# A two-layer fp32 encoder step: stacked sample tile, paired last tiles, 64-byte places and a new first load order in the projections

## The chip, the core and the metric

The kernel runs on one core of one Trainium2 chip. The metric is the device time of one execution in microseconds (us); the profile is one execution on the same core. All data is fp32; every matmul takes fp32r operands.

## What is computed

One inference step of a two-layer encoder, for a prompt of 1024 frames and a sample of 64 next frames that share all weights. Layer 0 projects its input into the parts of a gated MLP and of a windowed attention, and joins both by an output projection; layer 1 projects into the parts of a sparse attention that ranks keys by an indexer. After each mixer, and after each squared-ReLU MLP, comes a layer norm of `ALPHA * x + y`.

```
def ab_mixer(h, ...):
    u, va, qb, kb, vb = jnp.split(h @ w_in, AB_SPLITS, axis=-1)
    u = jax.nn.gelu(u)
    va = layer_norm(jax.nn.gelu(va), a_ln_g, a_ln_b)
    ...
    y = jnp.concatenate([a_out, b_out], axis=-1) @ w_out

def c_mixer(h, ...):
    qb, kb, vb, qib, kib, wi = jnp.split(h @ w_in, C_SPLITS, axis=-1)
    ...
    y = o.reshape(bsz, t, C_OUT) @ w_out

x = layer_norm(ALPHA * x + y, ln1_g[layer], ln1_b[layer])
x = layer_norm(ALPHA * x + sq_relu_mlp(x, ff_w1[layer], ff_w2[layer]), ln2_g[layer], ln2_b[layer])
```

D_MODEL is 1024, the MLP's width 4096, the input projections have 1792 and 1860 columns, the output projections 1024.

## The kernel before

The 1088 rows are nine tiles: tiles 0 to 7 of 128 prompt rows, and tile 8 (`SAMPLE`) of the 64 sample rows. Each fp32 operand is split into a high fp32r part and the rest (`hi`, `lo`), and each product is three matmuls per k-tile of 128: x_hi by w_hi (L294), x_hi by w_lo (L295) and x_lo by w_hi (L296), with the 128 (or 64) rows as the stationary operand and up to 512 weight columns moving. There are eight k-tiles, so a tile of one chunk of columns is 24 matmuls into one PSUM bank.

The stages follow each other: input projection of layer 0 (`block_ab_in`, four chunks j of 512, 512, 512 and 256 columns), its mixer, output projection and first norm (`block_layer`, two chunks of 512), MLP, input projection of layer 1 (`block_c_in`, chunks of 324, 512, 512, 512), its mixer, output projection, MLP.

`Stream` (L224) brings the weights of the projections in pieces, a quarter q of the k-tiles (two of eight) by the chunk's columns, 512 KB for 512 columns. Each piece passes four hands. SP loads it into one of two raw places; the load of piece n waits until the low part of piece n-2 is made (L253 to L254). ACT makes the high part (L270), once its slot, one of five, is free: the quarter of the chunk before that lay there must have been used by the last tile (`used`, counted after each of the first three quarters of tile 8, or `done` for the fourth; L264 to L269). DVE makes the low part (L275). PE waits for the low part in tile 0 of the chunk alone. Of the next chunk's pieces one can thus be made ahead, and the other three only while tile 8 of the chunk before runs.

PE takes the tiles of a chunk one after the other, each with all four quarters (`product`, L282). What each engine does is a written-out sequence. In `block_ab_in` ACT does gelu of a tile for the first two chunks (L471), DVE the rotary products (`rope`, L374) for the others, and the splits of the next chunk's pieces stand between the work for tile 7 and the work for tile 8, on ACT as on DVE:

```
if t == NT - 1:
    for n in st.next_pieces(j):
        st.split_hi(act, n)
if j < 2:
    g, r = j * NT + t, rows(t)
    act.wait_ge(done, g + 1)
    ...
```

`block_c_in` and the output projection do the same (rope on DVE; `add_resid`, L1151, on DVE). In chunk 1 of `block_c_in` each tile is followed by matmuls of the key ranking (`beside(t)`), whose results ACT (L1365) and DVE (L1383, L1403, L1409) take, and chunk 2 runs beside a bisection in which ACT and DVE alternate (L1450, L1458 to L1464). The banks are eight in `block_ab_in` and four in `block_c_in`.

At the program's start SP loads x tile 0, four weight pieces, the rope table and the norm's vectors, and only then x tiles 1 to 8, with two raw places for x (L417). SBUF places are rounded up to 32 bytes.

Of the kernel before, what the change touches and what calls it, by code (L numbers as in the profile page):

```python
# [24 lines left out]
ALU = mybir.AluOpType  # L25
# [95 lines left out]

KEY_QUADS = [range(s0, min(s0 + 4, KEY_SLOTS)) for s0 in range(0, KEY_SLOTS, 4)]
# [10 lines left out]
class Room:  # L133
# [16 lines left out]
def encoder(nc, aps):  # L150


    with ExitStack() as ctx:
# [23 lines left out]
        xt_hi = split.take("xt_hi", [P, KT, TOK], F32R)  # L177
        xt_lo = split.take("xt_lo", [P, KT, TOK], F32R)

        top_at = (nc.sbuf_usable_end - 4 * (sum(IDX_WIDTH) + 8 * RING + 2 * 8)) // 32 * 32  # L180
# [10 lines left out]
        w1_at = (split.end - 2 * 4 * KT * FC) // 32 * 32  # L191
# [6 lines left out]
        block_ab_in(nc, aps, split.from_here("ab_in_"), keep_b.from_here("ab_in_"), A, xt_hi, xt_lo, va, kb, vb, ident, ident_r, mhalf, ps)  # L198
        block_ab_mixer(nc, aps, split.from_here("ab_mix_"), A, va, kb, vb, ident, early_0, ps)

        block_layer(nc, aps, base.from_here("layer0_"), split.from_here("layer0w_"), 0, aps["x"], aps["ab_w_out"], A,
                    xt_hi, xt_lo, ident, mhalf, x2_stored, early_0, ps, early_c)
        block_c_in(nc, aps, Room(nc, "c_in_", split.at, rank0_at), Room(nc, "c_in_scratch_", act_at, act_at + 4 * NT * D),
                   A, xt_hi, xt_lo, kc, vc, ki, qi, wi, idx, top8, bits, ident_r, x2_stored, early_c, ps)
        block_c_mixer(nc, Room(nc, "c_mix_", max(keep_b.at, keep_c.at), top_at - piece), A, kc, vc, ki, qi, wi, idx, top8, bits,
                      ident, ident_r, early_1, ps)
        block_layer(nc, aps, base.from_here("layer1_"), split.from_here("layer1w_"), 1, aps["x2"], aps["c_w_out"], A,
                    xt_hi, xt_lo, ident, mhalf, y_stored, early_1, ps)
# [15 lines left out]
class Stream:  # L224
# [33 lines left out]
    def split_hi(self, act, n):  # L258
        w = self.chunks[n // 4][1]
        if n < self.n_early:  # L260
# [21 lines left out]
    def product(self, pe, out, t, j, xt_hi, xt_lo):  # L282

        a, b = tok(t)
        w = self.chunks[j][1]
        for q in range(4):
            n = 4 * j + q
            if t == 0:
                pe.wait_ge(self.lo_made, n + 1)
            s = n % W_SLOTS  # L290
            for k in range(QUARTER):
                kk = QUARTER * q + k
                first, last = kk == 0, kk == KT - 1
                pe.matmul(out[0:b - a, 0:w], xt_hi[:, kk, a:b], self.hi[:, s, k, 0:w], start=first, stop=False)  # L294
                pe.matmul(out[0:b - a, 0:w], xt_hi[:, kk, a:b], self.lo[:, s, k, 0:w], start=False, stop=False)  # L295
                mm = pe.matmul(out[0:b - a, 0:w], xt_lo[:, kk, a:b], self.hi[:, s, k, 0:w], start=False, stop=last)  # L296
            if t == NT - 1 and q < 3:
                mm.then_inc(self.used, 1)
        mm.then_inc(self.done, 1)
# [84 lines left out]
def block_ab_in(nc, aps, room, x_room, A, xt_hi, xt_lo, va, kb, vb, ident, ident_r, mhalf, ps):  # L384
# [4 lines left out]
    with ExitStack() as s:  # L389
# [3 lines left out]
        st = Stream(nc, c, tag, room, aps["ab_w_in"], chunks, done)  # L393
        ln = Norm(nc, c, tag, room, "a_ln", A_WIDTH, aps["a_ln_g"], aps["a_ln_b"])
        xr = x_room.take("xt_raw", [P, 2, KT, P], F32)
        table = room.take("rope_table", [P, NT, P], F32)
        tmp = room.take("rope_tmp", [P, 2, 2, 8, HD], F32)
        x_arrived = [c(nc.semaphore(tag + f"x_arrived{i}")) for i in range(2)]
# [13 lines left out]
        def _(sp):  # L412
            def load_x(t):
                a, b = tok(t)
                if t >= 2:
                    sp.wait_ge(x_lo, t - 1)
                sp.dma_start(xr[:, t % 2, :, 0:b - a], xT[:, :, a:b]).then_inc(x_arrived[t % 2], 16)  # L417


            load_x(0)  # L420
            for n in range(4):
                st.load(sp, n)
            sp.dma_start(table[:, 0:NP_TILES], aps["rope"][0:SEQ].rearrange("(t p) c -> p t c", p=P)).then_inc(table_arrived, 16)
            sp.dma_start(table[0:DEC, SAMPLE], aps["rope"][SEQ:TOK]).then_inc(table_arrived, 16)
            ln.load(sp)
            for t in range(1, NT):
                load_x(t)
            for n in range(4, st.n):
                st.load(sp, n)
# [15 lines left out]
        def _(act):  # L445
# [3 lines left out]
            def x_high(t):  # L449
                a, b = tok(t)  # L450
                act.wait_ge(x_arrived[t % 2], 16 * (t // 2 + 1))
                act.copy(xt_hi[:, :, a:b], xr[:, t % 2, :, 0:b - a]).then_inc(x_hi, 1)

            x_high(0)
            for n in range(4):
                st.split_hi(act, n)
            x_high(1)
            for j in range(len(chunks)):
                for t in range(NT):
                    if j == 0 and t + 2 < NT:  # L460
                        x_high(t + 2)
                    if j == 0 and t == NT - 2:
# [4 lines left out]
                    if j < 2:  # L467
                        g, r = j * NT + t, rows(t)
                        act.wait_ge(done, g + 1)
                        out = A[0:r, t, 0:A_WIDTH] if j == 0 else va[0:r, t]  # L470
                        act.activation(out, banks[g % 8][0:r], ACT.Gelu_apprx_tanh).then_inc(evac_act, 1)  # L471
# [6 lines left out]
        def _(dve):  # L478
# [7 lines left out]
            def x_low(t):  # L486
                a, b = tok(t)
                dve.wait_ge(x_hi, t + 1)
                dve.tensor_tensor(xt_lo[:, :, a:b], xr[:, t % 2, :, 0:b - a], xt_hi[:, :, a:b],
# [3 lines left out]
            for n in range(4):  # L493
                st.split_lo(dve, n)
            for t in range(1, NT):
                x_low(t)
            st.split_lo(dve, 4)
            dve.wait_ge(table_arrived, 32)
            for j in range(len(chunks)):
                for t in range(NT):  # L500
                    g, r = j * NT + t, rows(t)
                    turn = tmp[0:r, g % 2]
                    if t == NT - 1:
                        for n in st.next_pieces(j):
                            st.split_lo(dve, n)
                    if j == 1:
# [1828 lines left out]
```

## Time and profile before

| what | value |
|---|---|
| time, median of 3 runs | 2733.34 us (2730.18 to 2734.15) |
| time of the profiled execution | 2730.42 us |
| its span, first to last instruction | 2728.7 us |
| mean granted TensorE clock | 0.977 |
| PE busy | 2599.6 us, 95% of the span |
| DVE, ACT, POOL busy | 1441.3, 990.4, 195.7 us |
| input projection of layer 0 | 0 to 198 us, PE busy 180.21 us |
| output projection and norm of layer 0 | 297 to 425 us, PE busy 125.89 us |
| input projection of layer 1 | 1204 to 1416 us, PE busy 196.72 us |
| output projection and norm of layer 1 | 1824 to 1955 us, PE busy 125.13 us |

The profile gives, for each engine, how long it was busy and for whom it waited. A timeline row has the start, the duration, the engine, the source line, the operation with its tiles, and in brackets the idle time before it with what ended that. Matmuls overlap their neighbours, so a matmul's cost is read from start to start, not from its duration.

### The profile page before, as it was taken

What the parts mean: (1) busy time and instruction counts of PE and PEld (TensorE: products, weight loads), DVE (VectorE), ACT (ScalarE), POOL (GpSimd) and SP (SyncE); (2) the same over time, 40 slices, a digit from 0 to 9 for tenths busy, and PEclk for the clock granted to TensorE, in tenths of its full rate; (3) what the DMA queues carried; (4) which work ended last, traced back from release to release, by engine and by line L of the source; (5) the groups of instructions that cost most, each with busy time, mean ns of one, the idle gap of its engine ahead of it and who ended that gap; (6) DMA issues with size and microseconds to landing.
All of it is one profiled execution on the core that took longest, in us unless ns stands there. A gap on an engine that the chain in (4) does not pass through costs nothing. (4 is left out here: it accounts for less than half of the span.)

```text
span 2728.7 us, 36418 instructions
## 1 busy us (share of the span) xinstructions
PE 2599.6 (95%) x14188; PEld 2285.4 (84%) x14188; DVE 1441.3 (53%) x2748; ACT 990.4 (36%) x1890; POOL 195.7 (7%) x170
## 2 busy tenths in 40 slices
PE   7999999999999999989988998889999999999997
PEld 6777789998989999868666888777898989989896
DVE  2435364444444444475667789963634444443446
ACT  3206334232322223222667655562532322223132
POOL 0300031000000000130013000000300000000004
PEclk9999899999999999989988998999999999999999
DMA  4110311110101011121110000012110101011011
GB/s 135 51 28 16 110 41 62 47 46 31 61 31 61 31 52 41 43 99 32 34 50 1 1 1 1 9 55 95 56 47 31 61 31 61 31 31 61 31 47 66
DMA packets 81279, 124.25 MB, mean 46 GB/s; under 512 B 6224, under 2 KB 54736, under 8 KB 81168
## 3 DMA queue, kind: packets, MB, share of 16 engines
q1 hardware_dynamic: 81168, 122.74, 13.7%
q8 instruction: 74, 1.21, 0.2%
q14 instruction: 37, 0.30, 0.0%
HBM read 110.98 MB, written 11.75 MB: 45 GB/s over the span
## 5 line engine op out<-in xcount | busy, mean ns | idle before, releaser
L1222 PE MATMUL psum<-xt_hi,layer_w_hi 128*128 128x384 f32 (+1 forms) x1536 | 506.1, 329 | 3.2 <-DVE xt_lo L853 3.2
L1224 PE MATMUL psum<-xt_hi,layer_w_lo 128*128 128x384 f32 (+1 forms) x1536 | 505.8, 329 | 0.0
L1223 PE MATMUL psum<-xt_lo,layer_w_hi 128*128 128x384 f32 (+1 forms) x1536 | 505.6, 329 | 0.0
L1137 DVE TENSOR_TENSOR act<-psum,act 128x512 f32<-128x512 f32 x540 | 367.6, 689 | 256.0 <-PE psum L1260 253.1
L1258 PE MATMUL psum<-layer_w_hi,layer_h_split 128*128 128x512 f32 x1024 | 400.0, 391 | 2.8 <-DVE layer_h_split L1125 1.6
L1259 PE MATMUL psum<-layer_w_lo,layer_h_split 128*128 128x512 f32 x1024 | 399.3, 390 | 0.0
L1260 PE MATMUL psum<-layer_w_hi,layer_h_split 128*128 128x512 f32 x1024 | 399.1, 390 | 0.0
L1222 PEld LDWEIGHTS psum<-xt_hi,layer_w_hi 128*128 128x128 f32 x1536 | 289.0, 188 | 4.7 <-DVE xt_lo L853 3.5
L1223 PEld LDWEIGHTS psum<-xt_lo,layer_w_hi 128*128 128x128 f32 x1536 | 288.9, 188 | 1.3
L1224 PEld LDWEIGHTS psum<-xt_hi,layer_w_lo 128*128 128x128 f32 x1536 | 289.0, 188 | 0.0
L1125 DVE TENSOR_TENSOR layer_h_split<-layer_h_raw,layer_h_split 128x384 fp32r<-128x384 f32 (+1 forms) x192 | 98.3, 512 | 353.3 <-ACT layer_h_split L1038 353.3
L1013 ACT CAST layer_w_hi<-layer_w_raw 128x2048 fp32r<-128x2048 f32 x30 | 57.2, 1906 | 595.1 <-PE psum L1262 595.1
L1034 ACT ACTIVATE layer_h_raw<-psum 128x384 f32<-128x384 f32 (+1 forms) x192 | 90.8, 473 | 415.4 <-PE psum L1224 411.6
L1258 PEld LDWEIGHTS psum<-layer_w_hi,layer_h_split 128*128 128x128 f32 x1024 | 192.2, 188 | 43.9 <-issue 2.4
L1260 PEld LDWEIGHTS psum<-layer_w_hi,layer_h_split 128*128 128x128 f32 x1024 | 192.2, 188 | 40.7
L1259 PEld LDWEIGHTS psum<-layer_w_lo,layer_h_split 128*128 128x128 f32 x1024 | 192.3, 188 | 39.1
L2233 PE MATMUL psum<-c_v,c_mix_probs_T 128*128 128x64 f32 (+2 forms) x1248 | 164.6, 277 | 0.0
L342 POOL TENSOR_TENSOR layer_ln_rstd<-layer_ln_var,minus_half 128x1 f32<-128x1 f32 (+1 forms) x36 | 38.1, 1059 | 1761.1 <-DVE layer_ln_var L337 1761.1
L2233 PEld LDWEIGHTS psum<-c_v,c_mix_probs_T 128*128 128x128 f32 (+2 forms) x1248 | 153.4, 194 | 3.4 <-issue 0.2
L2020 ACT ACTIVATE c_mix_probs<-c_mix_scores,c_mix_minus_max 128x128 f32<-128x128 f32 (+8 forms) x144 | 108.9, 756 | 42.1 <-DVE c_mix_minus_max L2092 41.9
L294 PE MATMUL psum<-c_in_w_hi,xt_hi 128*128 128x512 f32 (+3 forms) x288 | 109.5, 380 | 14.1 <-DVE c_in_w_lo L275 14.0
L294 PE MATMUL psum<-ab_in_w_hi,xt_hi 128*128 128x512 f32 (+3 forms) x288 | 106.7, 370 | 15.8 <-DVE ab_in_w_lo L275 12.1
(234 smaller groups left out, 4195.3 us busy)
## 6 DMA issues: line engine op xcount, KB each, us to landing
layer_w_raw<-in_ff_w SPq DMA_DIRECT2D x64, 1024.0 KB, 6.3
ab_in_w_raw<-in_ab_w_in SPq DMA_DIRECT2D x12, 512.0 KB, 4.1
c_in_w_raw<-in_c_w_in SPq DMA_DIRECT2D x12, 512.0 KB, 3.9
ab_in_xt_raw<-in_xT SPq DMA_DIRECT2D x8, 512.0 KB, 4.3
layer_resid<-in_x SPq DMA_DIRECT2D x16, 256.0 KB, 2.7
x_scratch<-act SPq DMA_DIRECT2D x8, 512.0 KB, 2.6
layer_resid<-x_scratch SPq DMA_DIRECT2D x16, 256.0 KB, 2.7
out_y_prompt<-act SPq DMA_DIRECT2D x8, 512.0 KB, 2.6
```

Of the source, the lines that this page charges most:

```text
L294: pe.matmul(out[0:b - a, 0:w], xt_hi[:, kk, a:b], self.hi[:, s, k, 0:w], start=first, stop=False)
L1034: act.activation(raw, banks[g % 3][:, 0:b - a], ACT.Relu).then_inc(relu_done, 1)
L1125: dve.tensor_tensor(h_lo(buf, f, a, b), raw[:, 0:b - a], h_hi(buf, f, a, b), ALU.subtract).then_inc(h_lo_made, 1)
L1137: dve.tensor_tensor(acc, banks[4 + g % 4][0:r], acc, ALU.add).then_inc(y_read, 1)
L1222: pe.matmul(out, w1_hi[:, k, w], xt_hi[:, k, a:b], start=(k == 0), stop=False)
L1223: pe.matmul(out, w1_hi[:, k, w], xt_lo[:, k, a:b], start=False, stop=False)
L1224: mm = pe.matmul(out, w1_lo[:, k, w], xt_hi[:, k, a:b], start=False, stop=(k == KT - 1))
L1258: pe.matmul(out, h_hi(hb, f, a, b), high, start=(n == 0), stop=False)
L1259: pe.matmul(out, h_hi(hb, f, a, b), low, start=False, stop=False)
L1260: mm = pe.matmul(out, h_lo(hb, f, a, b), high, start=False, stop=end)
L2020: act.activation(E[0:r, x % 2, 0:nk], S[0:r, x % 2, 0:nk], ACT.Exp, bias=nm[0:r, p % 2, h:h + 1], scale=-1.0, accum_out=rs[0:r, p % 2, h:h ...
L2233: mm = pe.matmul(banks[6 + b][0:r, o:o + HD], pT[0:w, x % 2, kb, 0:r], vc[0:w, slot0(t) + kb, kv * HD:(kv + 1) * HD], start=(kb == 0), sto ...
```

## The change

Four things.

1. The sample tile is stacked. Its high and low parts lie side by side as one stationary of 128 rows, so that a k-tile takes two matmuls (stacked by w_hi, high by w_lo) in place of three: 96 fewer in the 12 chunks. Rows 64 to 127 of the bank then hold the product of the low part, and DVE adds them to the upper rows: a copy and an add (`Fold`) in the 8 chunks of the input projections, one more add in `add_resid` for the 4 of the output projections.
2. In every chunk of the input projections, and in the first of each output projection, the last two tiles run as a pair, quarter by quarter (`LAST_TWO`, `together`). In the first chunk of all, tiles 0 and 1 do too.
3. All SBUF places are rounded to 64 bytes, and x's splits are laid out anew; `w2_lo` moves, and with it the place of its first split on DVE.
4. In the first stage x has four raw places, the first two weight pieces two places of their own, and the loads come as x0, w0, x1, w1, w2, w3, x2 to x8, w4, the norm's vectors, the rope table.

```diff
+LAST_TWO = [[t] for t in range(NT - 2)] + [range(NT - 2, NT)]
...
-        self.at += -(-size // 32) * 32
+        self.at += -(-size // 64) * 64
...
-    def product(self, pe, out, t, j, xt_hi, xt_lo):
+    def product(self, pe, tiles, j, xt, ready):
         w = self.chunks[j][1]
         for q in range(4):
             n = 4 * j + q
+            for t, out in tiles:
+                a, b = tok(t)
+                r = b - a
+                if q == 0:
+                    ready(t)
+                if t == 0:
+                    pe.wait_ge(self.lo_made, n + 1)
+                for k in range(QUARTER):
...
+                    if t < SAMPLE:
+                        pe.matmul(out[0:r, 0:w], xt.high(kk, t), w_hi, start=first, stop=False)
+                        pe.matmul(out[0:r, 0:w], xt.high(kk, t), w_lo, start=False, stop=False)
+                        mm = pe.matmul(out[0:r, 0:w], xt.low(kk, t), w_hi, start=False, stop=last)
+                    else:
+                        if not last:
+                            pe.matmul(out[0:2 * r, 0:w], xt.sample(kk), w_hi, start=first, stop=False)
+                        mm = pe.matmul(out[0:r, 0:w], xt.high(kk, t), w_lo, start=False, stop=False)
+                        if last:
+                            mm = pe.matmul(out[0:2 * r, 0:w], xt.sample(kk), w_hi, start=False, stop=True)
+                if t == NT - 1 and q < 3:
+                    mm.then_inc(self.used, 1)
+                if q == 3:
+                    mm.then_inc(self.done, 1)
...
+class Fold:
...
+    def add(self, dve, out, bank):
+        self.n += 1
+        dve.tensor_copy(out, bank[DEC:2 * DEC, 0:out.shape[1]]).then_inc(self.low_copied, 1)
+        dve.wait_ge(self.low_copied, self.n)
+        dve.tensor_tensor(out, bank[0:DEC, 0:out.shape[1]], out, ALU.add).then_inc(self.folded, 1)
...
             load_x(0)
-            for n in range(4):
+            load_first(0)
+            load_x(1)
+            load_first(1)
+            for n in (2, 3):
                 st.load(sp, n)
...
+                for tiles in [range(0, 2)] + LAST_TWO[2:] if j == 0 else LAST_TWO:
+                    st.product(pe, [(t, banks[(j * NT + t) % 8]) for t in tiles], j, xt, ready)
...
+                if t == SAMPLE:
+                    added.then_inc(high_added, 1)
+                    dve.wait_ge(high_added, j + 1)
+                    added = dve.tensor_tensor(out, bank[DEC:2 * DEC], out, ALU.add)
...
-                    if group == ("x1", 2 * (NT - 2) + 1):
-                        w2_low(dve, 0)
...
+                if i == 0:
+                    ln1.wait_done(dve, NT - 1)
+                    w2_low(dve, 0)
...
+                for tiles in LAST_TWO:
+                    st.product(pe, [(t, banks[(j * NT + t) % 4]) for t in tiles], j, xt, ready)
                     if j == 1:
-                        beside(t)
+                        for t in tiles:
+                            beside(t)
```

The order on SP at the program's start, before (`xt_raw` are the raw places of x, `w_raw` those of the weights):

```order
L417 DMA ab_in_xt_raw<-in_xT 128x8x128
L255 DMA ab_in_w_raw<-in_ab_w_in 128x2x512 x4
L423 DMA ab_in_rope_table<-in_rope 128x8x128
L424 DMA ab_in_rope_table<-in_rope 64x128
L323 DMA ab_in_a_ln_g<-in_a_ln_g 128x512
L324 DMA ab_in_a_ln_b<-in_a_ln_b 128x512
L417 DMA ab_in_xt_raw<-in_xT 128x8x128 x7
```

and with the change (places named `act` are borrowed from the activations' buffer):

```order
L475 DMA ab_in_xt_raw<-in_xT 128x8x128
L478 DMA act<-in_ab_w_in 128x2x512
L475 DMA ab_in_xt_raw<-in_xT 128x8x128
L478 DMA act<-in_ab_w_in 128x2x512
L276 DMA ab_in_w_raw<-in_ab_w_in 128x2x512 x2
L475 DMA act<-in_xT 128x8x128 x2
L475 DMA ab_in_xt_raw<-in_xT 128x8x128 x2
```

Tile 1 of x moved from behind all four weight pieces, the table and the vectors to behind the first piece.

PE at the end of chunk 0 of `block_ab_in`, before: the last k-tile of tile 7, then the first of tile 8.

```order
L294 MATMUL psum<-ab_in_w_hi,xt_hi 128x512
L295 MATMUL psum<-ab_in_w_lo,xt_hi 128x512
L296 MATMUL psum<-ab_in_w_hi,xt_lo 128x512
L294 MATMUL psum<-ab_in_w_hi,xt_hi 64x512
L295 MATMUL psum<-ab_in_w_lo,xt_hi 64x512
L296 MATMUL psum<-ab_in_w_hi,xt_lo 64x512
```

With the change, from the second k-tile of a quarter of tile 7 through tile 8's same quarter to tile 7's next one:

```order
L323 MATMUL psum<-ab_in_w_hi,xt_hi 128x512
L324 MATMUL psum<-ab_in_w_lo,xt_hi 128x512
L325 MATMUL psum<-ab_in_w_hi,xt_lo 128x512
L328 MATMUL psum<-ab_in_w_hi,xt_lo 128x512
L329 MATMUL psum<-ab_in_w_lo,xt_lo 64x512
L328 MATMUL psum<-ab_in_w_hi,xt_lo 128x512
L329 MATMUL psum<-ab_in_w_lo,xt_lo 64x512
L323 MATMUL psum<-ab_in_w_hi,xt_hi 128x512
```

Three quarters of tile 8 moved ahead of the last quarter of tile 7.

ACT at the same place, before: gelu of tile 7, the high parts of the next four pieces, gelu of tile 8.

```order
L471 ACTIVATE act<-psum 128x512
L270 CAST ab_in_w_hi<-ab_in_w_raw 128x1024 x4
L471 ACTIVATE act<-psum 64x512
```

With the change (gelu of tiles 5 to 7, then the pieces):

```order
L543 ACTIVATE act<-psum 128x512 x3
L293 CAST ab_in_w_hi<-ab_in_w_raw 128x1024 x4
L543 ACTIVATE act<-ab_in_rope_tmp 64x512
```

Tile 7's gelu stands ahead of the casts as before; tile 8's reads the folded sum.

## Rows read from the trace of the kernel before

**Rows 1.** The page: busy us, share of the span and instructions of each engine.

```profile
PE 2599.6 (95%) x14188; PEld 2285.4 (84%) x14188; DVE 1441.3 (53%) x2748; ACT 990.4 (36%) x1890; POOL 195.7 (7%) x170
```

**Rows 2.** Waits of PE: for whom, us in total, times, longest.

```profile
PE psum L294 <- DVE ab_in_w_lo L275: 12.1, 5, 9.0
```

**Rows 3.** Timeline of PE at the program's start.

```profile
9.03 0.77 PE L294 MATMUL psum<-ab_in_w_hi,xt_hi 128*128 128x512 f32 x1 [9.03 <-DVE ab_in_w_lo L275]
...
24.12 0.50 PE L294 MATMUL psum<-ab_in_w_hi,xt_hi 128*128 128x512 f32 x1 [3.70 <-DVE xt_lo L489]
...
31.32 0.39 PE L294 MATMUL psum<-ab_in_w_hi,xt_hi 128*128 128x512 f32 x1
```

**Rows 4.** Timeline of ACT at the program's start.

```profile
6.57 1.05 ACT L270 CAST ab_in_w_hi<-ab_in_w_raw 128x1024 fp32r<-128x1024 f32 x1 [0.31 <-DMA ab_in_w_raw<-in_ab_w_in]
7.88 1.05 ACT L270 CAST ab_in_w_hi<-ab_in_w_raw 128x1024 fp32r<-128x1024 f32 x1 [0.25 <-DMA ab_in_w_raw<-in_ab_w_in]
...
21.76 1.04 ACT L452 CAST xt_hi<-ab_in_xt_raw 128x1024 fp32r<-128x1024 f32 x1 [4.31 <-DMA ab_in_xt_raw<-in_xT]
```

**Rows 5.** Timelines of PE and ACT around the end of chunk 0, block_ab_in.

```profile
58.52 0.39 PE L294 MATMUL psum<-ab_in_w_hi,xt_hi 128*128 128x512 f32 x1
...
63.96 0.40 PE L294 MATMUL psum<-ab_in_w_hi,xt_hi 128*64 128x512 f32 x1
...
69.48 0.39 PE L294 MATMUL psum<-ab_in_w_hi,xt_hi 128*128 128x512 f32 x1
...
74.03 0.50 PE L294 MATMUL psum<-ab_in_w_hi,xt_hi 128*128 128x512 f32 x1 [0.30 <-DVE ab_in_w_lo L275]
...
64.16 0.60 ACT L471 ACTIVATE act<-psum 128x512 f32<-128x512 f32 x1 [3.91 <-PE psum L296]
65.60 1.05 ACT L270 CAST ab_in_w_hi<-ab_in_w_raw 128x1024 fp32r<-128x1024 f32 x1 [0.84 <-PE psum L296]
```

**Rows 6.** Timelines of ACT, DVE and PE at the ends of the other chunks.

```profile
115.28 1.06 ACT L270 CAST ab_in_w_hi<-ab_in_w_raw 128x1024 fp32r<-128x1024 f32 x1
...
163.39 0.69 DVE L379 TENSOR_TENSOR ab_in_rope_tmp<-psum,ab_in_rope_table 128x512 f32<-128x512 f32 x1 [3.36 <-PE psum L296]
...
165.79 0.69 DVE L275 TENSOR_TENSOR ab_in_w_lo<-ab_in_w_raw,ab_in_w_hi 128x512 fp32r<-128x512 f32 x1 [0.31 <-ACT ab_in_w_hi L270]
...
355.74 1.23 DVE L275 TENSOR_TENSOR layer0w_w_lo<-layer0w_w_raw,layer0w_w_hi 128x1024 fp32r<-128x1024 f32 x1 [1.76 <-ACT layer0w_w_hi L270]
...
1240.13 2.36 DVE L275 TENSOR_TENSOR c_in_w_lo<-c_in_w_raw,c_in_w_hi 128x1024 fp32r<-128x1024 f32 x2 [0.34 <-ACT c_in_w_hi L270]
...
1247.47 0.50 PE L294 MATMUL psum<-c_in_w_hi,xt_hi 128*128 128x512 f32 x1 [1.75 <-DVE c_in_w_lo L275]
...
1301.48 2.34 DVE L275 TENSOR_TENSOR c_in_w_lo<-c_in_w_raw,c_in_w_hi 128x1024 fp32r<-128x1024 f32 x2
...
1361.94 0.79 PE L294 MATMUL psum<-c_in_w_hi,xt_hi 128*128 128x512 f32 x1 [6.60 <-DVE c_in_w_lo L275]
...
1885.54 2.36 DVE L275 TENSOR_TENSOR layer1w_w_lo<-layer1w_w_raw,layer1w_w_hi 128x1024 fp32r<-128x1024 f32 x2 [2.04 <-ACT layer1w_w_hi L270]
```

**Rows 7.** All instructions of one line: an add on DVE with 64 rows.

```profile
L1135 DVE TENSOR_TENSOR act<-psum,act x60: 692/694/695, 488.9 to 2715.9; 64x512 f32<-64x512 f32 x60
```

**Rows 8.** Windows: length, busy of PE (x), PEld, DVE, ACT, POOL, granted clock, DMA, GB/s.

```profile
9.03:14.30 5.27, 5.27 (x12) 3.77 (x12) 1.83 (x2) 1.04 (x1) 0.00 (x0) 1.00 0.69 183
1830.90:1833.50 2.60, 0.31 (x2) 0.00 (x0) 1.06 (x1) 1.87 (x2) 0.00 (x0) 1.00 0.35 133
1834.00:1837.50 3.50, 3.50 (x10) 2.70 (x10) 0.98 (x1) 0.00 (x0) 0.00 (x0) 0.53 0.70 198
1248.50:1252.00 3.50, 3.50 (x17) 2.90 (x16) 3.36 (x10) 0.79 (x1) 0.00 (x0) 1.00 0.81 230
```

**Rows 9.** Timeline of PE in the first product of the MLP of layer 0.

```profile
419.87 0.34 PE L1222 MATMUL psum<-xt_hi,layer_w_hi 128*128 128x384 f32 x1
...
422.87 0.34 PE L1224 MATMUL psum<-xt_hi,layer_w_lo 128*128 128x384 f32 x1
```

More of the change, by code:

```diff
@@ L176, in encoder @@
         split = Room(nc, "", max(keep_b.at, keep_c.at))
[L177 to L180 removed]
+        wide = split.from_here("layer_")
+        xt, xw = Split(split, SEQ), Split(wide, TOK)
+        top_at = (nc.sbuf_usable_end - 4 * (sum(IDX_WIDTH) + 8 * RING + 2 * 8)) // 64 * 64
         top = Room(nc, "c_", top_at)
@@ L185, in encoder @@
         bits = top.take("threshold_bits", [P, len(BISECTED)], I32)
-        w1_at = (split.end - 2 * 4 * KT * FC) // 32 * 32
+        w1_at = (split.end - 2 * 4 * KT * FC) // 64 * 64
         piece = 4 * QUARTER * COLS
@@ L259, in split_hi @@
         w = self.chunks[n // 4][1]
-        if n < self.n_early:
+        if n < self.n_early and isinstance(self.early_arrived, list):
+            act.wait_ge(self.early_arrived[n], 16)
+        elif n < self.n_early:
             act.wait_ge(self.early_arrived, 16 * self.n_early)
@@ L287, in product @@
             n = 4 * j + q
-            if t == 0:
-                pe.wait_ge(self.lo_made, n + 1)
             s = n % W_SLOTS
[L291 to L296, printed above, removed]
@@ L468, in _ @@
                         g, r = j * NT + t, rows(t)
-                        act.wait_ge(done, g + 1)
                         out = A[0:r, t, 0:A_WIDTH] if j == 0 else va[0:r, t]
-                        act.activation(out, banks[g % 8][0:r], ACT.Gelu_apprx_tanh).then_inc(evac_act, 1)
+                        if t < SAMPLE:
+                            act.wait_ge(done, g + 1)
+                            src = banks[g % 8][0:r]
+                        else:
+                            act.wait_ge(fold.folded, j + 1)
+                            src = other(g, COLS)
+                        act.activation(out, src, ACT.Gelu_apprx_tanh).then_inc(evac_act, 1)
                     if j == 1 and t >= 1:
@@ L505, in _ @@
                             st.split_lo(dve, n)
+                    if t == SAMPLE:
+                        dve.wait_ge(done, g + 1)
+                        if j >= 2:
+                            dve.wait_ge(evac_act, 2 * NT)
+                            dve.wait_ge(evac_dve, g - 2 * NT)
+                        fold.add(dve, other(g, chunks[j][1]), banks[g % 8])
+                        dve.wait_ge(fold.folded, j + 1)
                     if j == 1:
@@ L534, in _, with ready @@
             for j in range(len(chunks)):
-                for t in range(NT):
-                    g = j * NT + t
+                def ready(t):
                     if j == 0:
                         pe.wait_ge(x_lo, t + 1)
-                    before = g - 8
+                    before = j * NT + t - 8
                     if before >= 0:
@@ L1293, in _, with ready @@
                     _, j, t = group
-                    pe.wait_ge(freed, max(k - 7, number[("mix", 2 * t + 1)] + 1 if j == 0 else 0))
-                    st.product(pe, banks[bank_number(group)], t, j, xt_hi, xt_lo)
+                    def ready(t):
+                        k = number[("out", j, t)]
+                        pe.wait_ge(freed, max(k - 7, number[("mix", 2 * t + 1)] + 1 if j == 0 else 0))
+                    together = [t]
+                    if j == 0 and t >= NT - 2:
+                        together = [NT - 2, NT - 1] if t == NT - 2 else []
+                    if together:
+                        st.product(pe, [(t, banks[bank_number(("out", j, t))]) for t in together], j, xw, ready)
                 else:
@@ L1559, in block_c_in @@
         tmp = room.take("rope_tmp", [P, 2, 8, HD], F32)
+        whole, fold = A[0:DEC, SAMPLE, COLS:D], Fold(nc, c, tag)
         over = scratch.from_here(tag)
@@ L1699, in _ @@
                         dve.wait_ge(read, g)
+                    if t == SAMPLE:
+                        fold.add(dve, whole[:, 0:chunks[j][1]], banks[g % 4])
+                        dve.wait_ge(fold.folded, j + 1)
+                        bank = whole
                     if j == 0:
@@ L1781, in _, with ready @@
             for j in range(len(chunks)):
-                for t in range(NT):
+                def ready(t):
                     g = j * NT + t
```

143 lines of the change are left out of this document (87 added, 56 removed).

## The prediction

> **What bounds the kernel now.** The page says that PE is busy 95% of the span [rows 1], so I read for two things: how much PE work the change removes, and what PE waits for where that work was. The list of PE's waits has at its head, among those that the change can reach, the low part of a weight piece in the input projection of layer 0 [rows 2]; the timelines then show where. At the start the first matmul begins at 9.03 us, and tile 1, which waited 3.70 us for x, at 24.12; tile 2 starts at 31.32 [rows 3]. At the end of a chunk a full tile takes 63.96 - 58.52 = 5.44 us (0.227 per matmul), the sample tile 5.52 (0.230), and in the next chunk's first tile PE meets a piece that is not ready [rows 5]. In layer 1's input projection that wait is once 6.60 us [rows 6]. So the sample tile's matmuls are not simply removable time: behind them the next pieces are made.
>
> **The change part by part.**
>
> *Start.* ACT's rows show pieces landing 7.88 - 6.57 = 1.31 us apart while the queue is full, and x tile 1 not before 21.76 [rows 4]. In the new order x1 is the third load and the four pieces and x2 are among the first seven, so by that spacing x1 lands near 8, w3 near 13, x2 near 15. Each needs 2.3 us more in ACT and DVE, and the first two tiles take each piece twice, so I expect no PE wait: the first 12 matmuls at 5.27 / 12 = 0.43 us as now, though that window shows no lower clock [rows 8], the other 36 at 0.23. Tile 2 then starts at 9.03 + 12 x 0.43 + 36 x 0.23 = 22.7 in place of 31.32: **-8.7**. If x1 or a piece is 2.7 us late it is -6, at best -9.5.
>
> *Fewer matmuls.* 96 are dropped: 80 of 512 columns at 0.23, 8 of 324 and 8 of 256 at, by columns, 0.15 and 0.12, in all 20.6 us. This is a saving only where PE does not arrive at a piece that is late anyway, which the next part takes chunk by chunk.
>
> *The pair, at the chunk ends.* Before, tile 7 ended 5.44 after its start T and the pair's work at T + 10.96. Now three quarters of the sample tile (12 matmuls, 2.76 us) stand ahead of tile 7's last quarter: tile 7 ends at T + 8.20, the pair at T + 9.12. The slots come free much earlier. But ACT and DVE run in their written order, and there the work on tile 7's bank still stands ahead of the next chunk's splits. Gelu of tile 7 started at 64.16, right behind its product, and the split behind it at 65.60 after 0.84 idle [rows 5]. Tile 7 ends 2.76 later, so the gelu does, and the split comes 2.76 - 0.84 = +1.9 later. From there all is a chain: split, low part, next load of the raw place, split, low part, PE in the fourth quarter. PE, 10.96 - 9.12 = 1.84 earlier at the place, waits longer there and resumes later. The same reckoning, 2.76 less the idle time ahead of the split, elsewhere [rows 6]: chunk 1 to 2, no idle at 115.28: +2.8. Chunk 2 to 3, 0.31: +2.4. Layer 0's output projection, 1.76: +1.0; layer 1's, 2.04: +0.7. Layer 1's input projection, chunk 0 to 1 (324 columns, by columns 12 x 0.15 = 1.8 in place of 2.76), 0.34: +1.4. Chunk 1 to 2: the ranking matmuls of tile 7, which came right after it at T + 5.44, now come after the pair at T + 9.12, and their consumers on ACT and DVE run without a gap up to the split at 1301.48: +3.7. Behind it come the bisection steps, which alternate between ACT and DVE through the whole chunk up to the 6.60 us wait at 1361.94; I take them as the bound there, so they carry the lateness on and add the fold on DVE, which stands ahead of them. A fold is a copy and an add of 64 rows by 512: 694 ns each [rows 7], with the gap between them 1.5: +1.5.
>
> *The ends without a next piece.* Layer 1's input projection: -1.84 of matmuls, then rope of tile 7 comes later (from 163.39 with 0.31 idle before 165.79 it takes 2.1 [rows 6]), less the 0.92 of the last sample quarter, +1.2, and the fold +1.5: +0.9. Layer 0's, half as wide: +0.5. The second chunk of each output projection has no pair: -1.84, and one add of 0.7: -1.1, twice. The second-product split that is moved behind the first piece's work costs nothing: it is wanted only after a whole further first product, and SP's later load of the piece behind it has that same cover.
>
> *Clock.* A wait of some 2.5 us is followed by 3.5 us at a granted clock of 0.53, which is the 1.2 GHz level, in [rows 8] (1830.9 to 1837.5): 3.5 x 0.47 = 1.65 us lost. Behind the 3.70 us wait at the start the stretch of tile 1 took 7.20 us in place of 5.44, 1.76 lost [rows 3]. Behind the 1.75 us wait at 1247.47 the clock stayed 1.00 [rows 6, 8]. The new waits, two in a chunk's first tile, are some 2.7 to 3.5 us for the longer one at six of the chunk ends (1.84 saved, plus the shift, less what the second quarter already waits). That lies between rows of both kinds: 0 to 6 x 1.7 = 10. I take three of six: **+5**.
>
> *64-byte places.* In the MLP's first product 17 matmuls of 384 columns took 422.87 - 419.87 = 3.00, 0.1765 each [rows 9]; its weights lay, by the offsets, 32 off a 64-byte place. The 512-column matmuls, whose operands already lay on one, take 0.227, so 128 columns fewer at full clock (0.0533) would be 0.1737. The excess of 2.8 ns on 16 x 4 x 8 x 3 x 2 = 3072 such matmuls is 9 us at most. Nothing ties it to the place; the DVE and ACT splits have no row that does either. Taken: 0, bound -9.
>
> *Sum.* -8.7 + 1.9 + 2.8 + 2.4 + 0.5 + 1.0 + 0.7 - 2.2 + 1.4 + 3.7 + 1.5 + 0.9 = +5.9; with the clock +10.9 on the profiled 2730.42: 2741.3. The median of the runs shown stands 2.9 above that execution, so **2744** against 2733.34.
>
> The Trainium skill (TensorE: Matmul & The Clock Gate, "Wait — 56ns, not 53.3ns?") gives a warm matmul of 512 columns 215.7 ns from start to start; by it the dropped 80 would be worth an estimated 1.1 us less. The rows of this case have 227 to 230, and they decide.
>
> **The rivals.** What a run can tell from no change is about 0.2%, 5.5 us.
>
> *Pieces do come early (faster).* If the work on tile 7 does not hold the splits back, because the scheduler's order or a wait that I misread lets them start at the first freed slot (T + 2.28), the chain ends before PE wants the fourth quarter. Then the chunk ends cost nothing, the dropped matmuls' 20.6 count in good part, and the start's 8.7 stays: -13 to -25, 2708 to 2720. For it: the slots are freed 4.5 us earlier. Against it: gelu stands ahead of the four casts in the order of the change, and had ended 0.84 before the cast in [rows 5]. It decides at 2.76 against that idle time. 13%.
>
> *Held, at full clock.* The same edges without half clock: +6, 2739 (half of it above 5.5, half below). 28%.
>
> *The places speed up the first product.* -9 on top of the forecast or of the former: 2730 to 2738, about the same. 11%.
>
> *All six waits at half clock,* and the shifted load of the MLP's weights seen too: +17 to +22, 2750 to 2755. 8%.
>
> *The change does less than it says at the start:* a third load in the queue lands late, so 2.7 us of the 8.7 are lost; this is inside the range of the forecast.
>
> **How the numbers follow.** The forecast, edges held and some half clock, +8 to +15: 40%. Faster by more than 0.2% is the first rival and a little of the third: 14%. The same: half of the full-clock case and most of the third: 24%. Slower: 40 + 14 + 8: 62%. The range leaves out the fast rival and the upper part of the slowest case, and takes in the edges at full clock, the start between -6 and -9.5, and the places: 2729 to 2753.
>
> **What would show it.** In the profile after: tile 2 of the first chunk starting near 22.7; the gelu of tile 7 of chunk 0 8.2 us after that tile's first matmul, with the casts right behind; a wait of PE of 2.5 to 3.5 us for the low part in the first tile of chunks 1 and 2 and in both output projections; granted clock near 0.5 behind some of them; 0.1765 per 384-column matmul unchanged; and PE's waits for the projections' low parts grown from 12.1 us [rows 2] in layer 0's. Wrong it would be if casts ran before that gelu, if the waits shrank, or if the 384-column spacing fell.

## The result, and the profile after

The change is slower: 2764.8 us (2753.7 to 2773.7, 4 executions) against 2733.7, a ratio of 1.0099 with a 95% interval of 1.0069 to 1.0129. Once more beside new executions of the kernel before it took 2760.2 us (6 executions), ratio 1.0085 (1.0060 to 1.0110). The sign was as forecast, the size was not: 2744 was predicted, with a range up to 2753. The profiled execution took 2753.7 us, its span is 2752.0 us.

The page of the change, its span and PE's busy time, against [rows 1]:

```profile
span 2752.0 us, 36252 instructions
...
PE 2601.4 (95%) x14092; PEld 2280.5 (83%) x14092; DVE 1452.5 (53%) x2768; ACT 992.0 (36%) x1890; POOL 196.8 (7%) x170
```

96 matmuls are gone, and PE is busy 1.8 us longer. So it is not waiting alone that grew: matmuls that are left have become longer, at a lower clock or for another reason. By stages, from the first matmul of one to the first of the next, in us, with what the prediction said beside (its +5 for the clock stood over all of them):

| stage | before | change | moved | predicted, without clock |
|---|---|---|---|---|
| input projection, layer 0 | 187.0 | 188.5 | +1.5 | -1.1 |
| mixer, layer 0 | 104.6 | 104.2 | -0.4 | 0 |
| output projection, layer 0 | 113.4 | 116.0 | +2.6 | -0.1 |
| MLP, layer 0 | 791.6 | 798.1 | **+6.5** | 0 |
| input projection, layer 1 | 211.3 | 219.7 | +8.4 | +7.5 |
| mixer, layer 1 | 409.6 | 409.4 | -0.2 | 0 |
| output projection, layer 1 | 117.8 | 119.6 | +1.8 | -0.4 |
| MLP, layer 1 | 769.8 | 773.0 | **+3.2** | 0 |
| sum | | | +23.4 | +5.9 |

**Start.** PE in the change: tile 2 of the first chunk starts at 21.81, against 31.32 in [rows 3]. 22.7 was predicted; the run of matmuls 0.43 us apart at the start was nine long in place of twelve. (The granted clock of 1.00 in the first window of [rows 8] says nothing of that run: the column reads 1.00 from 1 to 5 us too, before any matmul.)

```profile
8.90 0.76 PE L323 MATMUL psum<-ab_in_w_hi,xt_hi 128*128 128x512 f32 x1 [8.90 <-DVE ab_in_w_lo L298]
...
21.81 0.39 PE L323 MATMUL psum<-ab_in_w_hi,xt_hi 128*128 128x512 f32 x1
```

**The end of chunk 0.** The timelines of PE (tile 7's first matmul, then the second and the fourth quarter of the next chunk's first tile) and of ACT (tile 7's gelu, the splits behind it), against [rows 5]:

```profile
49.01 0.39 PE L323 MATMUL psum<-ab_in_w_hi,xt_hi 128*128 128x512 f32 x1
...
60.39 0.50 PE L323 MATMUL psum<-ab_in_w_hi,xt_hi 128*128 128x512 f32 x1 [0.69 <-DVE ab_in_w_lo L298]
...
66.84 0.50 PE L323 MATMUL psum<-ab_in_w_hi,xt_hi 128*128 128x512 f32 x1 [3.40 <-DVE ab_in_w_lo L298]
...
57.43 0.60 ACT L543 ACTIVATE act<-psum 128x512 f32<-128x512 f32 x1 [7.62 <-PE psum L325]
57.93 1.99 ACT L293 CAST ab_in_w_hi<-ab_in_w_raw 128x1024 fp32r<-128x1024 f32 x2
```

The gelu comes 8.42 us after tile 7's first matmul (8.2 predicted), the casts right behind it, and PE resumes 66.84 - 49.01 = 17.83 after T, in place of 74.03 - 58.52 = 15.51: +2.3, where +1.9 was predicted. The list of PE's waits has grown as the prediction wanted it; before, beside the line of [rows 2]:

```profile
PE psum L294 <- DVE c_in_w_lo L275: 14.0, 5, 6.6
...
PE psum L294 <- DVE layer1w_w_lo L275: 5.5, 3, 2.5
...
PE psum L294 <- DVE layer0w_w_lo L275: 1.3, 1, 1.3
```

With the change:

```profile
PE psum L323 <- DVE ab_in_w_lo L298: 20.8, 7, 8.9
PE psum L323 <- DVE c_in_w_lo L298: 19.9, 8, 7.1
...
PE psum L323 <- DVE layer1w_w_lo L298: 8.6, 3, 3.8
PE psum L323 <- DVE layer0w_w_lo L298: 6.8, 4, 3.4
```

Behind five of the six waits named, and behind one more at the second chunk end of layer 1's input projection, the clock fell to its 1.2 GHz level; behind the one at the end of chunk 1 of layer 0 (2.92 us) it did not. (When the change ran once more, e11 below, it was four of the six, and the one more.) Windows behind the first, the second and the third wait, columns as in [rows 8]:

```profile
67.50:70.60 3.10, 3.10 (x9) 2.44 (x8) 2.58 (x3) 0.42 (x1) 0.00 (x0) 0.51 0.77 189
...
120.50:123.00 2.50, 2.50 (x11) 2.08 (x12) 1.91 (x3) 0.49 (x1) 0.00 (x0) 1.00 0.50 151
170.10:172.90 2.80, 2.80 (x14) 2.80 (x15) 2.70 (x6) 0.00 (x0) 0.00 (x0) 0.50 0.00 0
```

**What no step had.** The second product of the MLP, 104 matmuls of 512 columns, as one piece of each kernel's timeline of PE: its first matmul and the first of the product behind it. The kernel before:

```profile
513.22 0.40 PE L1258 MATMUL psum<-layer_w_hi,layer_h_split 128*128 128x512 f32 x1
...
536.85 0.34 PE L1222 MATMUL psum<-xt_hi,layer_w_hi 128*128 128x384 f32 x1
```

The change:

```profile
518.33 0.39 PE L1348 MATMUL psum<-layer_w_hi,layer_h_split 128*128 128x512 f32 x1
...
542.44 0.34 PE L1312 MATMUL psum<-layer_xt_hi,layer_w_hi 128*128 128x384 f32 x1
```

23.63 / 104 = 0.2272 us became 24.11 / 104 = 0.2318, with no wait between: 0.48 us in each of 28 such products, 13.4 us. (In the two last products of a layer, which run over w1's places too, nothing moved.) The first product's 384-column matmuls went from 176.7 to 175.6 ns, -3.4 over 3072. 13.4 - 3.4 = 10.0, and the two MLP stages show 6.5 + 3.2 = 9.7. That the two differ is the clock: behind a wait at a first product's start, one stretch of 3.4 us ran at the lower level in each kernel, before in layer 1, with the change in layer 0. Windows in it, before and with the change:

```profile
1957.20:1960.40 3.20, 3.20 (x14) 3.20 (x13) 1.12 (x2) 1.69 (x4) 0.00 (x0) 0.50 0.79 310
```

```profile
429.50:432.70 3.20, 3.20 (x12) 3.20 (x13) 0.56 (x1) 3.07 (x7) 0.00 (x0) 0.50 0.02 5
```

### The profile page after: what moved, and what is told of

Read it like the earlier page. It is cut to its first block and busy times, and to the rows that moved or that the text cites. A ratio compares the mean times of both kernels' runs of the same rounds, so it can differ in the third digit from the quotient of the medians.

```text
span 2752.0 us, 36252 instructions
## 1 busy us (share of the span) xinstructions
PE 2601.4 (95%) x14092; PEld 2280.5 (83%) x14092; DVE 1452.5 (53%) x2768; ACT 992.0 (36%) x1890; POOL 196.8 (7%) x170
## 5 line engine op out<-in xcount | busy, mean ns | idle before, releaser
L1312 PE MATMUL psum<-layer_xt_hi,layer_w_hi 128*128 128x384 f32 (+1 forms) x1536 | 504.3, 328 | 2.0 <-DVE layer_xt_lo L935 2.0
L1313 PE MATMUL psum<-layer_xt_lo,layer_w_hi 128*128 128x384 f32 (+1 forms) x1536 | 503.7, 328 | 0.0
L1314 PE MATMUL psum<-layer_xt_hi,layer_w_lo 128*128 128x384 f32 (+1 forms) x1536 | 503.7, 328 | 0.0
L1348 PE MATMUL psum<-layer_w_hi,layer_h_split 128*128 128x512 f32 x1024 | 404.1, 395 | 2.8 <-DVE layer_h_split L1209 1.6
L1350 PE MATMUL psum<-layer_w_hi,layer_h_split 128*128 128x512 f32 x1024 | 403.6, 394 | 0.0
L1312 PEld LDWEIGHTS psum<-layer_xt_hi,layer_w_hi 128*128 128x128 f32 x1536 | 288.6, 188 | 3.5 <-DVE layer_xt_lo L935 2.3
L1313 PEld LDWEIGHTS psum<-layer_xt_lo,layer_w_hi 128*128 128x128 f32 x1536 | 288.5, 188 | 1.3
L1314 PEld LDWEIGHTS psum<-layer_xt_hi,layer_w_lo 128*128 128x128 f32 x1536 | 288.5, 188 | 0.0
L2197 DVE CUSTOM_DVE_ANT_0 c_mix_scores<-psum,c_idx_scores 64x320 f32<-64x320 f32 (+6 forms) x112 | 92.4, 825 | 51.5 <-PE psum L2315 38.6
L323 PE MATMUL psum<-c_in_w_hi,xt_hi 128*128 128x512 f32 (+1 forms) x256 | 100.0, 391 | 19.9 <-DVE c_in_w_lo L298 19.9
```

What stands on the lines that cost most here:

```text
L323: pe.matmul(out[0:r, 0:w], xt.high(kk, t), w_hi, start=first, stop=False)
L1312: pe.matmul(out, w1_hi[:, k, w], xw.hi[:, k, a:b], start=(k == 0), stop=False)
L1313: pe.matmul(out, w1_hi[:, k, w], xw.lo[:, k, a:b], start=False, stop=False)
L1314: mm = pe.matmul(out, w1_lo[:, k, w], xw.hi[:, k, a:b], start=False, stop=(k == KT - 1))
L1348: pe.matmul(out, h_hi(hb, f, a, b), high, start=(n == 0), stop=False)
L1350: mm = pe.matmul(out, h_lo(hb, f, a, b), high, start=False, stop=end)
```

## Experiments

Two theories for the projections, pair or not pair, and for the MLP the place of an operand against all else. Spacings below are means from start to start over all matmuls of the shape, of the three terms.

### The pair undone (e1_unpaired)

```diff
-LAST_TWO = [[t] for t in range(NT - 2)] + [range(NT - 2, NT)]
+LAST_TWO = [[t] for t in range(NT)]
...
-                    if j == 0 and t >= NT - 2:
-                        together = [NT - 2, NT - 1] if t == NT - 2 else []
```

> The change with tiles 7 and 8 one after the other again in every chunk; all else stays, the stacked sample tile and the first stage's order too. If the pair holds back the work on tile 7 and with it the next splits, each chunk end gives its shift back: 2.3 + 2.8 + 2.7 in the input projection of layer 0, 1.5 and 1.2 in the output projections, 1.8 + 3.7 in layer 1's, 1.7 at the two ends, 17.6 us in all, and most of the six half-clock stretches behind the waits go too (6 x 1.7 = 10): span 2722 to 2732 against 2752.0 of the change, tile 7's gelu 5.4 to 5.7 us after the tile's first matmul. If the pair is not the cause, it stays within 5 us of the change.

2738.3 us (10 executions), ratio to the kernel before 1.000 (0.998 to 1.002). The span, 2737.2, is above what was expected, but by the untouched mixer of layer 1 alone, which took 417.2 us in place of 409.4 (below). The stages of the change went from 188.5 to 181.1, 116.0 to 111.4, 219.7 to 212.2 and 119.6 to 117.1: 22.0 us back, of the 17.6 + 10 expected, and both MLP stages stayed where the change has them (797.2 and 773.3). At the end of chunk 0 ACT's timeline shows the gelu again 5.64 us after tile 7's first matmul, which starts at 49.50, and PE waited 2.39 us in place of 3.40:

```profile
49.50 0.39 PE L323 MATMUL psum<-ab_in_w_hi,xt_hi 128*128 128x512 f32 x1
...
65.30 0.62 PE L323 MATMUL psum<-ab_in_w_hi,xt_hi 128*128 128x512 f32 x1 [2.39 <-DVE ab_in_w_lo L298]
```

```profile
55.14 0.60 ACT L543 ACTIVATE act<-psum 128x512 f32<-128x512 f32 x1 [4.84 <-PE psum L325]
56.12 2.00 ACT L293 CAST ab_in_w_hi<-ab_in_w_raw 128x1024 fp32r<-128x1024 f32 x2 [0.38 <-PE psum L329]
```

In the change's order of work on ACT and DVE, the pair costs about 22 us. That the time is level with the kernel before has two sides: the four stages of the change are 7.7 us shorter than there, by the start and the stacked tile, and the two MLP stages 9.2 longer.

### One operand of the second product moved on the kernel before (e2, e3)

```diff
-        w2_hi, w2_lo = [h_room.take(n, [P, FT, D], F32R) for n in ("w2_hi", "w2_lo")]
+        w2_hi = h_room.take("w2_hi", [P, FT, D], F32R)
+        h_room.at += 4 * FT * D
...
+        w2_lo = Room(nc, tag, room.at + 32).take("w2_lo", [P, FT, D], F32R)
```

(96 in place of 32 in the second; the raw places move up to make room, the first split of w2's low part comes where the change has it, and so does a wait of SP ahead of the next stage's first pieces.)

> The kernel before with the low part of w2 alone moved: to the place that it has in the change (70848), with its first split moved as in the change. Its start then has the same remainder by 128 bytes (64) as the high part of w2 and the split activations have. If a place far off is what makes the second product slower, its matmuls go from 227.2 to about 232 ns from start to start and the time rises by some 13 us. If it is the remainder by 128 bytes, in which the change's low part (64) differs from the two others (0), they stay at 227 and the time within 3 us of the kernel before.

> As the run before it, with the low part of w2 64 bytes further (70912): its remainder by 128 bytes is 0 while the high part and the activations have 64. By the remainder: about 232 ns and +13 us against the kernel before. By the distance: the same as the run before it, whichever that is.

Neither theory held. (A remainder by 128 is what is left of a start address when it is divided by 128.) With equal remainders by 128 the spacing rose to 231.3 ns, the MLP stages by 5.2 and 3.7 us, and the time to 2746.0 (ratio 1.0037, 1.0019 to 1.0056). The page's line of the second product's first term, before and in e2 (busy us, mean ns of one):

```profile
L1258 PE MATMUL psum<-layer_w_hi,layer_h_split 128*128 128x512 f32 x1024 | 400.0, 391 | 2.8 <-DVE layer_h_split L1125 1.6
```

```profile
L1262 PE MATMUL psum<-layer_w_hi,layer_h_split 128*128 128x512 f32 x1024 | 403.8, 394 | 2.8 <-DVE layer_h_split L1128 1.6
```

64 bytes further, with unequal ones, it was 229.3 ns, the stages +2.3 and +0.6, and the time 2734.4 (1.000, 0.998 to 1.002). The place of this one operand is enough to make the second product slower, on the kernel before, with its matmuls and waits as they were. (In layer 1 the stretch at the lower clock of the kernel before is absent, which is why it shows less there.) But a distance cannot tell 70848 from 70912, and the remainder by 128 points the wrong way.

### All remainders by 128 equal (e4_change_one_remainder)

```diff
-        w2_lo = room.from_here(tag).take("w2_lo", [P, FT, D], F32R)
+        w2_lo = Room(nc, tag, room.at + 64).take("w2_lo", [P, FT, D], F32R)
...
-        w1_at = (w_room.end - 2 * 4 * KT * FC) // 64 * 64
+        w1_at = (w_room.end - 2 * 4 * KT * FC) // 128 * 128
```

> The change with two places moved by 64 bytes: the low part of w2 to 70912 and both parts of w1 to 212864 and 221056, so that every operand of the matmuls of the MLP has the remainder 0 by 128 bytes. By the remainder: the second product falls from 231.9 to about 227 ns, the first (384 columns, 175.6 ns in the change, with remainders 0 and 64) to about 173.3, and the span from 2752 by 13.7 + 3072 x 0.0023 = 7 to about 2731. By the distance: the second product stays at 232.

A miss by half: the first product fell to 173.9 ns, as expected, the second stayed at 232.7, and the time at 2753.7 (ratio 1.0069, 1.0044 to 1.0094). The two products now differed in one thing: w1's remainder by 256 bytes had become that of x's splits (128), while the low part of w2 had 0 against 128.

### Remainders by 512 and by 256 (e5, e6)

The change again, with the low part of w2 at `room.at + 192` and w1 as in e4; then the low part alone at `room.at + 448`.

> The change with the low part of w2 at 71040 and w1 at 212864 and 221056, so that all operands of the MLP's matmuls, the high part of w2 (163712), the activations (171904) and x's splits among them, have the same remainder by 512 bytes (384). So far equal remainders by 128 bytes did not help the second product, and every product at its shortest spacing has operands with equal remainders by 512 (and 256). By that the second product falls from 231.9 to about 227 ns and the first to about 173.9 as in the run before: MLP stages 2 x (6.8 + 3.5) = 20 us shorter than the change's. By the distance of the place the second product stays at 230 to 233.

> The change with the low part of w2 alone at 71296: equal remainder by 256 bytes (128) with the high part and the activations, but not by 512 (128 against 384). If 256 is the step that counts, 227 ns in the second product; if 512, 230 or more. The first product stays at 175.6.

227.0 ns in the first, with the first product at 173.9, and the MLP stages 11.6 and 10.4 us shorter than the change's. 227.6 ns in the second: equal remainders by 256 are enough. (That second version ran once, 2735.5 us; what it shows is the spacing, and no verdict on the time.) The page's line of the second product's first term, of the change, then of e5 and of e6 (busy us, mean ns of one):

```profile
L1348 PE MATMUL psum<-layer_w_hi,layer_h_split 128*128 128x512 f32 x1024 | 404.1, 395 | 2.8 <-DVE layer_h_split L1209 1.6
```

```profile
L1348 PE MATMUL psum<-layer_w_hi,layer_h_split 128*128 128x512 f32 x1024 | 399.3, 390 | 2.8 <-DVE layer_h_split L1209 1.6
```

```profile
L1348 PE MATMUL psum<-layer_w_hi,layer_h_split 128*128 128x512 f32 x1024 | 400.0, 391 | 2.8 <-DVE layer_h_split L1209 1.6
```

e5's time, 2740.0 (ratio to the kernel before 0.999, 0.997 to 1.002), is by the ratios 25 to 29 us below the change's, 19 of them by the spacings (4.8 ns x 104 x 28 = 14.0 and 1.7 ns x 3072 = 5.2). The remainders by 256 bytes of the places, worked out from the kernels' offsets, with the spacing in ns:

| version | w2 high, low, activations | second product | x, w1 | first, 384 columns |
|---|---|---|---|---|
| before | 64, 64, 64 | 227.6 | 64, 224 | 176.7 |
| e2 | 64, 192, 64 | 231.3 | 64, 224 | 176.7 |
| e3 | 64, 0, 64 | 229.3 | 64, 224 | 176.6 |
| change | 128, 192, 128 | 231.8 | 128, 192 | 175.6 |
| e4 | 128, 0, 128 | 232.7 | 128, 128 | 173.9 |
| e5 | 128, 128, 128 | 227.0 | 128, 128 | 173.9 |
| e6 | 128, 128, 128 | 227.6 | 128, 192 | 174.7 |
| e10 | 64, 64, 64 | 227.0 | 64, 64 | 173.9 |

From the change to e4, e5 and e6 no place moves but those of w1 and of w2's low part. One cell stands aside: in e6 the first product gained 0.9 ns with no place of its own moved.

### w1 alone on the kernel before (e10_before_w1_same)

```diff
-        w1_at = (w_room.end - 2 * 4 * KT * FC) // 32 * 32
+        w1_at = (w_room.end - 2 * 4 * KT * FC) // 32 * 32 - 160
```

> The kernel before with w1's two parts alone moved down by 160 bytes, to 212800 and 220992, whose remainder by 256 and 512 is that of x's splits (64 and 320; it was 224 and 480). If equal remainders by 256 bytes are what the spacing hangs on, the first product's 384-column matmuls fall from 176.7 to about 173.8 ns, the MLP stages get 2 x 4.4 = 9 us shorter, and the second product stays at 227. If it was something else that came with the change's layout, they stay at 176.7.

173.9 ns, MLP stages 3.5 and 5.6 us shorter, 2726.1 us (12 executions), ratio 0.9966 (0.9947 to 0.9985). The kernel before had, in its first product, places with the same effect. The page's line of the first product, before and in this run:

```profile
L1222 PE MATMUL psum<-xt_hi,layer_w_hi 128*128 128x384 f32 (+1 forms) x1536 | 506.1, 329 | 3.2 <-DVE xt_lo L853 3.2
```

```profile
L1222 PE MATMUL psum<-xt_hi,layer_w_hi 128*128 128x384 f32 (+1 forms) x1536 | 502.5, 327 | 3.3 <-DVE xt_lo L853 3.3
```

### The pair kept, the splits first (e7_change_splits_first)

```diff
+def pieces_at(st, j, t):
+    n = st.next_pieces(j)
+    return n[:3] if t == NT - 2 else n[3:] if t == NT - 1 else []
...
-                    if t == NT - 1:
-                        for n in st.next_pieces(j):
-                            st.split_hi(act, n)
+                    for n in pieces_at(st, j, t):
+                        st.split_hi(act, n)
```

(likewise on DVE, in the output projections and in chunks 0 and 1 of layer 1's input projection; one residual load on SP goes behind the last piece there.)

> The change with its pairs, but ACT and DVE make the next chunk's first three pieces ahead of their work on tile 7, in the input projection of layer 0, in the output projections and in the first two chunks of layer 1's (SP's order of one load beside it). If the order on ACT and DVE is what turns the pair into a loss, PE's waits for pieces at these chunk ends, about 27 us in the change's trace, shrink to a few us, and the half clock behind them goes (5 x 1.7): span 2752.0 less 25 to 35. If the pair costs by itself (the change of stationary operand, the two banks), the waits go but the time does not.

2721.5 us (6 executions), ratio to the kernel before 0.9930 (0.9905 to 0.9956). The stages against the change: 188.5 to 172.7, 116.0 to 109.5, 219.7 to 209.8, 119.6 to 110.8: 41 us. The span, 2723.8, is 28 us below the change's, as expected, though the untouched mixer of layer 1 took 418.9 in place of 409.4 and the MLP stayed slow (798.5 and 775.2). Of the some 28 us that PE waited for pieces at these chunk ends nothing is left. At the end of chunk 0 tile 7 starts at 50.37, and PE goes on to the next chunk 9.13 later and runs through its first tile without a wait; DVE makes the pieces while the pair runs, and ACT's gelu stands behind its third cast:

```profile
50.37 0.39 PE L323 MATMUL psum<-ab_in_w_hi,xt_hi 128*128 128x512 f32 x1
...
59.50 0.39 PE L323 MATMUL psum<-ab_in_w_hi,xt_hi 128*128 128x512 f32 x1
```

```profile
54.09 1.23 DVE L298 TENSOR_TENSOR ab_in_w_lo<-ab_in_w_raw,ab_in_w_hi 128x1024 fp32r<-128x1024 f32 x1 [11.62 <-ACT ab_in_w_hi L293]
56.27 1.23 DVE L298 TENSOR_TENSOR ab_in_w_lo<-ab_in_w_raw,ab_in_w_hi 128x1024 fp32r<-128x1024 f32 x1 [0.95 <-ACT ab_in_w_hi L293]
60.07 1.23 DVE L298 TENSOR_TENSOR ab_in_w_lo<-ab_in_w_raw,ab_in_w_hi 128x1024 fp32r<-128x1024 f32 x1 [2.57 <-ACT ab_in_w_hi L293]
```

```profile
58.99 1.05 ACT L293 CAST ab_in_w_hi<-ab_in_w_raw 128x1024 fp32r<-128x1024 f32 x1 [2.75 <-DMA ab_in_w_raw<-in_ab_w_in]
59.94 0.59 ACT L547 ACTIVATE act<-psum 128x512 f32<-128x512 f32 x1
```

The third low part, that of the next chunk's fourth quarter, is ready at 60.07 + 1.23 = 61.30; PE wants it at 59.50 + 18 x 0.23 = 63.6. In the input projection of layer 0, PE's waits for pieces are down to one, the first of the program (second line); the 7.3 us of the first line are the wait behind the bisection, whose chunk end this run left as it was:

```profile
PE psum L323 <- DVE c_in_w_lo L298: 12.2, 4, 7.3
PE psum L323 <- DVE ab_in_w_lo L298: 9.4, 1, 9.4
```

So the pair is not a loss by itself. The order on ACT and DVE made it one, and the pair with that order mended is worth more than going without it (171.7 to 172.7 us in the input projection of layer 0, e7 and e9; 178.9 to 181.1 unpaired, e8 and e1). The mended order without the pair was not tried.

### Both causes together (e8, e9)

Unpaired with e5's places, then splits first with e5's places.

> The unpaired version with the MLP's places of equal remainder by 512: if the two causes add, it is faster than the kernel before by the 6.5 us of the first stage, 2 of the output projection and, in place of the 10 us that the places cost, 9 that they give: 15 to 20 us below the kernel before. If the places do not matter it stays with the unpaired version, level with the kernel before.

> Both repairs together on the change: the next pieces ahead of tile 7's work, and the MLP's operands at equal remainders by 512 bytes. If the two causes are separate and add, the time is that of the splits-first run (2721) less about 20 for the places: 2695 to 2708, a ratio of 0.983 to 0.989 to the kernel before. If the order's gain came from something that the places also touch, it stays above 2712.

2718.7 us, ratio 0.9928 (0.9897 to 0.9959), and 2703.2 us (2694.1 to 2710.1), ratio **0.9880 (0.9855 to 0.9904)**: as expected in both, so the two causes add. The last is the fastest version of this study, 1.2% below the kernel before.

### The change once more (e11_change_again)

> The change as it is, once more, to place its median: its profiled execution took 2753.7 us but three without a trace 2762.9 to 2773.7 at a lower mean clock. All profiled executions so far, of whatever version, differ by up to 25 us in layer 1's mixer, which no version touches (405 to 430 us), at a clock that differs too. If that is the spread of the change's runs, its stages outside the mixer come out within 2 us of those of the first profile, 2343 us in all, whatever the time is; if the change itself has a second course in a projection or MLP stage, that stage is longer.

The mixer of layer 1 took 422.6 us in place of 409.4; all else, 2759.8 - 422.6 = 2337.2, is 5 us less than in the first profile, so the expectation of 2 us in each stage is missed: layer 1's output projection is 3.1 shorter, its input projection 1.7, with fewer half-clock stretches behind waits. That mixer runs the same instructions in every version. Windows over it, in e6, in the change, in this run and in e3:

```profile
1429.80:1835.10 405.30, 354.28 (x2612) 313.59 (x2612) 333.12 (x763) 260.88 (x625) 43.08 (x26) 0.94 0.02 6
```

```profile
1435.46:1844.87 409.41, 359.68 (x2613) 319.20 (x2613) 333.26 (x763) 261.50 (x625) 43.11 (x26) 0.92 0.02 6
```

```profile
1432.90:1855.50 422.60, 375.47 (x2612) 335.05 (x2612) 334.16 (x762) 261.55 (x625) 43.23 (x27) 0.88 0.02 6
```

```profile
1419.50:1849.80 430.30, 386.21 (x2612) 346.15 (x2612) 334.73 (x763) 262.02 (x625) 43.27 (x26) 0.85 0.02 6
```

DVE and ACT are equally busy in all four; the granted clock goes from 0.94 to 0.85 and the stage from 405 to 430 us with it. This is the largest difference between the profiles outside the stages that were changed, and why stages were compared rather than single totals. What sets the clock's course there from one execution to the next was not tried.

## Why the prediction was wrong

The failed step is *64-byte places*, "Taken: 0, bound -9". It looked at one operand that lay 32 bytes off, found at most a gain there, and let the second product pass because its operands "already lay" on 64-byte places. They did so before and after, and yet their common remainder by 256 bytes was lost when the low part of w2 moved. That term measured +9.7 us (13.4 - 3.4 = 10.0 by the spacings). The bound named, -9, is what e10 shows to be there for the kernel before (3.5 + 5.6), but by another condition than the one the change meets. The prediction named a 384-column spacing that falls as a sign of being wrong; it fell, 176.7 to 175.6, and the larger part of the error was in the product beside it.

The rest, point by point. *Start*, -8.7: right (tile 2 at 21.8, 9.5 earlier; its own sum as written comes to 22.5, not 22.7). *The pair at the chunk ends*: right in mechanism and near in size; the edge worked out at +1.9 was +2.3, and e7 shows that the order on ACT and DVE is the cause. *Clock*: three of six waits were taken; behind five of the six the clock fell, and behind one more. With five, 5.9 + 5 x 1.65 = +14.2 stands against 23.4 - 9.7 = +13.7 measured outside the MLP, and each stage comes within about 1 us. With that and the 9.7 the sum gives 2754 for the profiled execution, which took 2753.7, and 2757 for the median. *Fewer matmuls*: right that their 20.6 us do not show while a late piece stands behind them; in e7 the input projection of layer 0 is 14.3 us shorter than in the kernel before, where the start (-8.7) and that stage's part of the dropped matmuls (24 x 0.23 + 8 x 0.12 = 6.5) make 15.2. *The ends and the fold*: not separated by any run. *Median over profile*, 2.9: the change's median stood 11.1 above its profiled execution, which fell on a fast mixer; in the repeat it stood 1.4 below. The rival "pieces do come early" named the right place: what it describes is e7, with the order on ACT and DVE changed.

Of the Trainium skill's 215.7 ns for a warm matmul of 512 columns (TensorE: Matmul & The Clock Gate, "Wait — 56ns, not 53.3ns?") no stream of these runs came nearer than 226.6 ns.

## What to carry to other kernels

Running two tiles in turns so as to free a resource early frees it only if the engines that wait for it are not standing in their written order behind the tile that the turns make late; move their work on the resource ahead as well. When places in SBUF are laid out anew, compare the spacing of matmuls in every stage, not only in those whose code changed: in streams at one matmul per 230 ns, start addresses of all operands of a product with equal remainders by 256 bytes were worth about 2% of such a matmul (231.8 to 227.0 ns). And compare stages when an untouched one varies by more than the effect.

## What the runs showed that was not expected

A matmul stream's spacing depends on the places of its operands. Where all operands of a product, moving and stationary, have equal remainders by 256 bytes, 512 columns take 227.0 to 227.6 ns and 384 columns 173.9; otherwise 229.3 to 232.7 and 174.7 to 176.7, in eight layouts without an exception for the 512-column product. By 128 bytes it does not hold (e2, e4). It is not a matter of one matmul's own two operands: in the second product only the term with w2's low part has unequal ones, and all three terms are slower (in the change 231.3, 232.0 and 232.4 ns; in e2 the term with unequal ones is the least slow, 229.8 against 231.0 and 232.7). And the sample tile's matmuls with 64 rows went the other way, from 232.6 to 229.5 ns with the change. In the change's layout the spacings repeat in a pattern of 15 matmuls (225 to 240 ns), in e4's, slow too, of three (236, 234, 230), in the fast ones of three (227, 227, 226), after a few longer ones at each product's start. What in the chip makes it so, these runs don't show.
